# First loads in the order of use, the first two weight chunks multiplied slice by slice behind the norm, and a plan computed with new durations

### What is the reference?

```python
for l in range(DEPTH):                      # DEPTH = 2
    h = rms_norm(x, ffn1_norm[l])
    x = x + 0.5 * swiglu(h, ffn1_w_gate[l], ffn1_w_up[l], ffn1_w_down[l])   # D_FF = 2816
    h = rms_norm(x, mix_norm[l])
    z = h @ w_in[l]                         # 1536 columns for three mixers
    ...                                     # windowed attention, chunked gating, causal pooling
    x = x + jnp.concatenate([y_attn, y_gmlp, y_pool], axis=-1) @ w_out[l]
    h = rms_norm(x, ffn2_norm[l])
    x = x + 0.5 * swiglu(h, ffn2_w_gate[l], ffn2_w_up[l], ffn2_w_down[l])
return rms_norm(x, final_norm)

def swiglu(h, w_gate, w_up, w_down):
    return (jax.nn.silu(h @ w_gate) * (h @ w_up)) @ w_down
```

### What does the change do?

The first loads are put in another order: X tile 0, the weights of chunks 0 and 1, X tile 1, those of chunks 2 and 3, X tile 2, with X tiles 1 and 2 now in two halves each. The other X tiles, the constants and the first mixer weights wait until the eighth load of the weight ring has landed, instead of the fourth. In run 0 the chunks 0 and 1 go as a pair: for each slice k of h, as soon as it is scaled, two gate and two up matmuls. The scheduler's durations and lags are replaced, among them all lags between engines, the weight loads (at 164 instead of 140 KB in a us, landing 0.8 instead of 1.5 us later), the transposes and GpSimd's and ScalarE's operations; so the order on every engine is a new one for the whole kernel. The arithmetic stays.

```diff
-X_LANDS = {(0, 0): 9.5, (0, 1): 11.0, (1, 1): 16.5, (2, 1): 21.0, (3, 1): 36.0, (4, 1): 42.0, (5, 1): 48.0}
-HEAD_GATE = {0: (0, 0), 1: (0, 1), 2: (1, 1), 3: (1, 1)}
+X_LANDS = {(0, 0): 9.7, (0, 1): 12.5, (1, 0): 21.2, (1, 1): 23.7, (2, 0): 32.4, (2, 1): 35.0, (3, 1): 90.0, (4, 1): 96.0, (5, 1): 102.0}
+W_LANDS = {0: 15.5, 1: 18.5, 2: 26.7, 3: 29.7}
+HEAD_GATE = {0: (0, 0), 1: (0, 0), 2: (1, 0), 3: (1, 0)}
...
 def t_act(n, ap=0):
-    return 0.19 + 0.093 * ap + n / 1200.0
+    return 0.175 + 0.07 * ap + n / 1200.0
...
 def t_pool(n):
-    return 0.19 + n * 0.0017
+    return 0.19 + n * 0.0019
...
+LAG = {("pe", "act"): 0.3, ("pe", "dve"): 0.31, ("pe", "pool"): 0.3, ("pe", "sp"): 0.3,
+       ("act", "pe"): 0.22, ("act", "act"): 0.16, ("act", "dve"): 0.13, ("act", "pool"): 0.2, ("act", "sp"): 0.1,
+       ("dve", "pe"): 0.22, ("dve", "act"): 0.13, ("dve", "dve"): 0.16, ("dve", "pool"): 0.2, ("dve", "sp"): 0.1,
+       ("pool", "pe"): 0.18, ("pool", "act"): 0.12, ("pool", "dve"): 0.2, ("pool", "pool"): 0.18, ("pool", "sp"): 0.1,
+       ("sp", "pe"): 0.15, ("sp", "act"): 0.12, ("sp", "dve"): 0.15, ("sp", "pool"): 0.15, ("sp", "sp"): 0.1}
+ISSUE = {"pe": 0.0, "act": 0.06, "dve": 0.06, "pool": 0.03, "sp": 0.0}
+
+
+def lag(a, e):
+    return LAG.get((a.eng, e), 0.12)
...
-        ld.op = self.op("pool", kind, ld, 1.0, gate, [ld.old], lag=0.5,
+        ld.op = self.op("pool", kind, ld, 0.57 if kind == "load_gu" else 0.76, gate, [ld.old], lag=0.5,
                         nbytes=128 * 4096 if kind == "load_gu" else 128 * G * 512)
...
+    def gate_pair(self, run, ld0, ld1, q, t):
+
+        a0, a1 = run.tiles[t]
+        n = (a1 - a0) * 128
+        s = Step("lead", a0=a0, a1=a1, c=q, i=t, run=run)
+        banks, out = [], []
+        for j, ld in ((0, ld0), (1, ld1)):
+            u = Step("up", a0=a0, a1=a1, j=j, c=q, i=t, run=run, load=ld)
+            g = Step("gate", a0=a0, a1=a1, j=j, c=q, i=t, run=run, load=ld, up=u)
+            fg, fu, st = self.fbank.take(g), self.fbank.take(u), self.stm.take(u)
+            g.prevs, u.prevs = (fg, st), (fu, st, g)
+            banks += [fg, fu]
+            out.append((g, u, st))
+        s.prevs = tuple(x for g, u, st in out for x in (g, u))
+        o = None
+        for k in range(8):
+            after = [run.norm.steps["scale", t, k], o] + ([ld0.op, ld1.op] if k == 0 else [])
+            o = self.op("pe", "lead", (s, k), t_mm(n, 4), after, banks + [ld0.old, ld1.old])
+        for (g, u, st), ld, fg, fu in zip(out, (ld0, ld1), banks[0::2], banks[1::2]):
+            g.op = o
+            a = self.op("act", "silu", g, t_act(n), [o], [fg, st], table="silu")
+            u.op = self.op("dve", "hidden", u, t_dve(n), [a, o], [fu, st])
+            run.hid[q, u.j, t] = u
+            ld.users.append(u)
...
-                for j in range(j0):
+                paired = j0 and run.n == 0
+                if paired:
+                    self.gate_pair(run, lds[0], lds[1], q, t)
+                for j in range(2 if paired else 0, j0):
                     self.gate_up(run, lds[j], q, j, t)
             for j in range(j0, G):
...
-        ld.op = self.op("pool", kind, ld, 1.0, [self.fw_loads[3].op], [ld.old], lag=0.3, nbytes=128 * 4096)
+        ld.op = self.op("pool", kind, ld, 0.57, [self.fw_loads[7].op], [ld.old], lag=0.3, nbytes=128 * 4096)
...
-        x_free, table, left = 0.0, "", len(self.ops)
+        x_free, table, left = 0.0, TABLE["sqrt"], len(self.ops)
...
-                        o.ready = max(o.ready, a.fin + (0.06 if a.eng == o.eng else 0.12) + o.lag)
+                        o.ready = max(o.ready, a.fin + lag(a, o.eng) + o.lag)
...
-            free[e] = best + length
+            free[e] = best + length - ISSUE[e]
             if o.xpose:
-                x_free = max(x_free, best + 1.0) + 0.9
-                o.fin = x_free + 2.0
+                x_free = max(x_free, best + 1.0) + 0.5
+                o.fin = x_free + 1.6
             elif o.nbytes:
-                dma[e] = max(dma[e], best + 1.5) + o.nbytes / 140e3
-                o.fin = dma[e] + 1.5
+                dma[e] = max(dma[e], best + 1.5) + o.nbytes / 164e3
+                o.fin = dma[e] + 0.8
+                if isinstance(o.s, Load) and o.s.gate >= 0:
+                    o.fin = W_LANDS[o.s.gate]
             else:
-                o.fin = best + length + (0.2 if e == "pe" else 0.0)
+                o.fin = best + length
             for h in o.holds:
...
+            def lead(s, k):
+                n = (s.a1 - s.a0) * 128
+                if k == 0:
+                    for x in s.prevs:
+                        ff_bank(x)
+                    for x in s.prevs:
+                        q.wait_ge(fw_in[x.load.slot], x.load)
+                q.wait_ge(scaled, (s.run.norm, s.i, k))
+                for x in s.prevs:
+                    o = (0 if x.kind == "gate" else 1024) + k * 128
+                    ins = e.matmul(fb(x)[:, 0:n], lhsT=FW[:, x.load.slot, o:o + 128], rhs=H[:, k, s.a0 * 128:s.a1 * 128],
+                                   start=k == 0, stop=k == 7)
+                    if k == 7 and x.kind == "gate":
+                        ins.then_inc(gate_mm.sem, gate_mm.tick(x))
+                    elif k == 7:
+                        ins.then_inc(up_mm.sem, up_mm.tick(x))
...
             load_x(0, 0, 0, 4)
             load_x(0, 1, 4, 8)
-            load_x(1, 1, 0, 8)
-            load_x(2, 1, 0, 8)
-            q.wait_ge(fw_in[3], plan.fw_loads[3])
+            q.wait_ge(fw_in[plan.fw_loads[0].slot], plan.fw_loads[0])
+            load_x(1, 0, 0, 4)
+            load_x(1, 1, 4, 8)
+            q.wait_ge(fw_in[plan.fw_loads[2].slot], plan.fw_loads[2])
+            load_x(2, 0, 0, 4)
+            load_x(2, 1, 4, 8)
+            q.wait_ge(fw_in[plan.fw_loads[7].slot], plan.fw_loads[7])
```

More of the change, by code:

```diff
@@ L281, in __init__ @@
         self.land = {k: Op(-1, "", "x", k, 0.0, [], [], [], fin=v) for k, v in X_LANDS.items()}
-        self.xw = {(b, k): self.land[tile_at(XTILES, b), k // 4 if b < 3 else 1] for b in range(NB) for k in range(8)}
+        self.xw = {(b, k): self.land[tile_at(XTILES, b), k // 4 if b < 9 else 1] for b in range(NB) for k in range(8)}
         self.runs = [Run(n=i, tiles=fast_tiles(r["b0"], r["b1"]) if i in FAST else split_tiles(r["b0"], r["b1"], 4),
@@ L381, in norm_tile @@
         for k in range(5 if tail else 8):
-            h.op = self.op("dve", "scale", (h, k), t_dve(n), [o, copied, h.op], [bank])
+            h.op = self.op("dve", "scale", (h, k), t_dve(n) + 0.055, [o, copied, h.op], [bank])
             nm.steps["scale", ti, k] = h.op
@@ L602, in g_tile @@
             o = self.op("act", "vgelu", s, t_act(256), [s.op], [bank, s.up], table="gelu")
-            s.op = self.op("act", "vsquare", s, t_act(256) + 0.1, [o, last and last.up], [bank, s.up])
+            s.op = self.op("act", "vsquare", s, t_act(256), [o, last and last.up], [bank, s.up])
             steps.append(s)
@@ L608, in g_tile @@
         for s in steps:
-            s.op = self.op("dve", "vnorm", s, t_dve(256) * 1.2, [g.op, self.vng], [s.up])
+            s.op = self.op("dve", "vnorm", s, 0.6, [g.op, self.vng], [s.up])
         g.prev = s.op
@@ L634, in p_tile @@
             for h in range(2):
-                d = self.op("dve", "pdiff", (s, h), t_dve(no) * 1.3, [o, old and old.bd_op], [(ea, eb)[h]])
+                d = self.op("dve", "pdiff", (s, h), t_dve(no) * 1.12, [o, old and old.bd_op], [(ea, eb)[h]])
                 if o0 <= OWNB < a1:
@@ L656, in score @@
         o = self.op("dve", "s_top", s, t_dve(256), [o], [bank, sm])
[L657 to L660, removed]
+        o = self.op("dve", "s_min", s, 0.16, [o, self.sink], [sm])
+        o = self.op("dve", "s_sink", s, 0.16, [o], [sm])
+        o = self.op("act", "exp", s, 0.94, [o], [bank, e, sm], table="exp")
+        r = self.op("dve", "s_total", s, 0.16, [o], [sm])
         r = self.op("dve", "s_over", s, 0.18, [r], [sm])
         o = self.op("pool", "pnorm", s, t_pool(256), [o, r], [e, sm, pm])
-        o = self.op("sp", "xpose", s, 0.8, [o], [pm, pt], xpose=True)
-        s.op = self.op("pool", "mask", s, 2 * t_pool(256), [o, self.masks], [pt], lag=2.5)
+        o = self.op("sp", "xpose", s, 1.2, [o], [pm, pt], xpose=True)
+        s.op = self.op("pool", "mask", s, 1.32, [o, self.masks], [pt], lag=2.5)
         return s
@@ L764, in consts @@
     def consts(self, l):
-        old, pools, sps = None, [self.fw_loads[3].op], []
+        old, pools, sps = None, [self.fw_loads[7].op], []
         if l == 1:
@@ L811, in may_start @@
                 asked[id(h.ring)] = k + 1
-                ends = sorted(0.0 if c is None else max(x.fin for x in c.ops) + 0.12 for c in h.ring.held if c is None or c.left == 0)
+                ends = sorted(0.0 if c is None else max(x.fin + lag(x, o.eng) for x in c.ops) for c in h.ring.held if c is None or c.left == 0)
                 if len(ends) <= k:
@@ L844, in schedule @@
```

(22 more changed lines are left out.)

### What did one profiled run look like?

The page is one execution under the profiler, slowest core; times in us unless marked ns, Lnnn a source line. Parts: engine busy times, 40 slices in busy tenths (PEclk is TensorE's granted clock), DMA queues, the critical chain, the costliest instruction groups (busy, mean ns, idle before and its releaser), DMA issues.

```text
span 2373.7 us, 44193 instructions; the slowest of 8 cores (2357.6 to 2373.7 us)
## 1 busy us (share of the span) xinstructions
PE 2292.6 (97%) x13349; PEld 1213.2 (51%) x13349; DVE 1482.1 (62%) x2890; ACT 870.1 (37%) x1930; POOL 1051.3 (44%) x1310
## 2 busy tenths in 40 slices
PE   6999999999999999899999999999999999999997
PEld 3566666555555445454455445554454644544344
DVE  4633365876565774846664666657858479574666
ACT  4311155432155332333333333453324543233335
POOL 2200133663124563555545555335734166436663
PEclk9999999999999999999999999999999999999999
DMA  9544434444434445344443444444455355454554
GB/s 216 89 70 67 67 59 81 69 75 78 67 61 83 77 77 89 62 64 76 71 76 64 67 68 71 74 83 75 77 88 77 64 89 83 63 81 72 106 103 120
DMA packets 111590, 189.83 MB, mean 80 GB/s; under 512 B 44288, under 2 KB 78208, under 8 KB 110720
## 3 DMA queue, kind: packets, MB, share of 16 engines
q0 software_dynamic: 66640, 159.93, 42.1%
q1 hardware_dynamic: 44720, 27.08, 4.4%
HBM read 329.83 MB, written 8.39 MB: 142 GB/s over the span
## 4 chain that ended last, share of the span: by engine, by line
PE 88%; DMA 3%; DVE 3%; issue 2%; ACT 1%; POOL 1%; SPq 0%; DVEq 0%; POOLq 0%; ACTq 0%
PE PS L1285 35%; PE PS L1310 25%; PE PS L1317 14%; PE PS L1383 5%; PE PS L1455 5%; PE PS L1392 2%; DMA s_PTs<-s_Pm 2%; PE PS L1407 1%; DVE s_aT L1838 1%; DMA s_X<-xT 1%; PE PS L1421 1%; DMA s_FW<-wgu 0%; DVE s_QT L1801 0%; POOL s_accb L2150 0%; DVE s_X L1849 0%
## 5 line engine op out<-in xcount | busy, mean ns | idle before, releaser
L1285 PE MATMUL PS<-s_H,s_FW 128*128 128x512 bf16 (+2 forms) x5088 | 917.6, 336 | 3.6 <-DMA s_FW<-wgu 3.6
L1310 PE MATMUL PS<-s_aT,s_FW 128*128 128x512 bf16 (+3 forms) x3600 | 680.2, 344 | 4.1 <-DVE s_X L1849 3.8
L1285 PEld LDWEIGHTS PS<-s_H,s_FW 128*128 128x128 bf16 x5088 | 472.6, 98 | 410.8 <-issue 12.2
L1310 PEld LDWEIGHTS PS<-s_aT,s_FW 128*128 128x128 bf16 x3600 | 334.9, 98 | 312.1 <-issue 14.8
L1849 DVE SCALAR_TENSOR_TENSOR s_X<-PS,s_X 128x512 f32<-128x512 f32 (+3 forms) x656 | 380.6, 596 | 169.3 <-PE PS L1310 166.7
L1784 DVE TENSOR_TENSOR s_aT<-s_stm,PS 128x512 bf16<-128x512 f32 (+2 forms) x318 | 182.0, 573 | 184.2 <-PE PS L1285 177.9
L2070 POOL DMA_DIRECT2D s_FW<-wgu x176 | 99.7, 567 | 336.7 <-PE PS L1310 218.8
L2075 POOL DMA_DIRECT2D s_FW<-wdn x128 | 94.8, 740 | 340.5 <-PE PS L1285 234.7
L1589 ACT ACTIVATE s_sqb<-s_X 128x768 bf16<-128x768 f32 (+2 forms) x176 | 132.9, 775 | 245.3 <-DVE s_X L1849 118.2
L1536 ACT ACTIVATE s_stm<-PS 128x512 f32<-128x512 f32 (+1 forms) x198 | 111.2, 561 | 274.8 <-PE PS L1285 268.1
L1766 DVE SCALAR_TENSOR_TENSOR s_stm<-s_stm,PS 128x512 f32<-128x512 f32 (+1 forms) x198 | 126.8, 640 | 102.7 <-ACT s_stm L1536 101.4
(11 more groups left out here) (107 smaller groups left out, 2504.4 us busy)
## 6 DMA issues: line engine op xcount, KB each, us to landing
s_FW<-wgu POOLq DMA_DIRECT2D x176, 512.0 KB, 5.5
s_FW<-wdn POOLq DMA_DIRECT2D x64, 384.0 KB, 4.6
s_FW<-wdn POOLq DMA_DIRECT2D x64, 320.0 KB, 4.3
s_MW<-win POOLq DMA_DIRECT2D x24, 512.0 KB, 5.6
s_MW<-wout POOLq DMA_DIRECT2D x16, 512.0 KB, 5.5
s_X<-xT SPq DMA_DIRECT2D x5, 1536.0 KB, 16.1
out<-s_X SPq DMA_DIRECT2D x6, 768.0 KB, 4.7
out<-s_X SPq DMA_DIRECT2D x6, 512.0 KB, 3.5
```

The source lines that it names most:

```text
L1285: ins = e.matmul(fb(s)[:, 0:n], lhsT=FW[:, s.load.slot, o + k * 128:o + (k + 1) * 128], rhs=H[:, k, s.a0 * 128:s.a1 * 128], start=k == 0, ...
L1310: ins = e.matmul(fb(s)[:, 0:n], lhsT=FW[:, s.load.slot, w0 + j * 128:w0 + (j + 1) * 128], rhs=aT[:, j, l0:l0 + n], start=j == 0, stop=j == ...
```

### How fast was the old version?

| what | before |
|---|---|
| median of 3 executions | 2376.47 us (2374.76 to 2378.37) |
| the profiled execution | 2375.28 us |
| its span on the slowest core | 2373.7 us (cores 2357.6 to 2373.7) |
| TensorE busy | 2292.6 us, 97% of the span |
| VectorE, GpSimd, ScalarE busy | 1482.1, 1051.3, 870.1 us |
| TensorE busy in the first fortieth of the span | six tenths, nine or more in nearly all others |

### What happened to the run time?

Run time went up by 0.54%.

The changed kernel is slower: 1.0054 of the kernel before, with a 95% interval of 1.0034 to 1.0074, which is about 13 us. Three executions took 2386.69, 2388.15 and 2391.12 us, beside a median of 2375.61 us for the kernel before (four executions; the 2376.47 further up is the median of three of them). The profiled execution took 2388.15 us, its slowest core (core 5) 2386.6 us.

A forecast was written before the change was run, and what follows sets the result against it. The prediction took TensorE in the start to be bound by its own fixed order. From 2376.5 us it took 13 for the earlier fifth chunk, added 1.5 for slow-clocked matmuls and took 1 for better durations: 2364 us, range 2351 to 2376.

The forecast's parts named there:

- the path through the start: First 66 us: X tile 2's landing, norm, pair, then weights would start chunk five at 53 instead of 66.50, 13 us earlier.
- now without X beside it: Start: chunk five's weights, loaded after the pair with no X travelling beside them, would land 5.5 us later, at 53.
- tile 0 of the first two chunks can follow the slices from about 19.0 us: Start: tile 0's matmuls of the first two chunks would follow the scaled slices of h and end near 25 us.
- The landing: Start: X tile 2, now last of the bytes that had all landed by 33.67 before, was put at 35 us.
- tile 0 took 10.3 us from its last X to its last scaled slice: Start: tile 0's norm duration, applied to X tile 2 landing at 35, would have it scaled by 45.5 us.
- The weights: Start: the fifth chunk's weights, loaded after the pair, would take 5.5 us by the page's median and land at 53.
- the re-ordering of the rest: Beyond 70 us: same work newly ordered on every engine, better durations saving 1 us, uncertain by 8 either way.
- The strongest way to a slower end: Beyond 70 us: the new order doubles TensorE's 33 us of idle, giving about 2397 us; slower was given 0.09.

### Why was the prediction wrong?

The change was forecast to save 12 us, nearly all in the first 66 us; it cost about 13. The step that failed is the path through the start: the fifth chunk was to begin at 53 us instead of 66.50, and it began at 70.85. The path took a landing, a norm, a pair and a load one after the other, and each was put too short; behind it a wait for down weights, 7.5 to 11.5 us on every core, was not foreseen at all. Two causes make up the loss, of some 6 us (X tiles 3 to 5 moved behind the eighth weight load) and some 8 us (the pair of chunks); the chained first loads with the new plan (0.9995 of the kernel before) and the new plan alone (1.0001) cost nothing.

- **X tiles 3 to 5 were moved into a busier stretch: the loss behind 70 us.** The prediction took their move only as relief for the fifth chunk's weights ("now without X beside it") and did not ask where the 4.5 MB would go instead. Before, they travelled from about 34 us on while TensorE had four chunks in its buffers and the ring asked for nothing until 55.68; one chunk paid with a wait of 3.62 us. This is the first weight load behind the four chunks in the timeline of the kernel before:

```profile
55.68 0.57 POOL L2070 DMA_DIRECT2D s_FW<-wgu  x1
```

  Behind the eighth weight load they go out at 77.01 us, when the ring turns over steadily, and the down weights issued at 81.06 reach TensorE only at 107.53. Every core waits 7.5 to 11.5 us there, and the slow-clocked matmuls behind the wait add 2.7 us (14.53 against 11.86). With X tiles 3 to 5 (and three small constants of their queue) alone put back behind the fourth weight load, the waits for down weights are gone and the ratio falls from 1.0054 to 1.0029.

  X is not all that stands ahead of that load. The first mixer weights and constants were put behind the eighth weight load too, and 1344 KB of them went out from 77.12 us on GpSimd's own queue, ahead of the down weights. X had landed by 97.4 us; from 98 to 108 us GpSimd's queue filled the DMA engines nearly alone (101% of their time, the other queue 6%). With X back these loads still went out late and no core waited, so they don't make the wait by themselves; X late with them early was not tried.

- **The pair: the loss ahead of 70 us.** The step "tile 0 of the first two chunks can follow the slices from about 19.0 us" asked only when h is ready. It is, from about 18.1 us on (the scalings start at 17.52), but the weights are not: the pair starts at 21.60 us, and at 28.95 with the pair added to the kernel before with the new plan. Its price was not seen at all: it fills all four accumulator banks and hands them over at once, so TensorE stops at every change between pair and single chunks, 1.30 + 1.45 + 0.30 + 0.97 + 2.68 = 6.70 us in all on the slowest core of the kernel that had the pair as its only addition to the new plan (in the changed kernel 0.66, 1.58, 0.98 and 0.30, 3.5 us). The pair added alone to the kernel with the new plan takes it from 1.0001 to 1.0034, and taken out of the changed kernel with X early, from 1.0029 to 0.9995: about 8 us both times. The stops are most of that and not all: with the pair added alone, idle time up to 110 us grew by 6.2 us on the median core, and the order of everything behind changed with it too.

- **X tile 2 was put at 35 us, 45.5 for its norm, 47 for its pair and 53 for the fifth chunk; it landed in two halves at 39.1 and about 41.0, and the rest came at 55.96, 62.59 and 70.85.** Of the 17.85 us missing, 6.0 are the landing, 4.4 the norm, 5.1 the pair and 2.3 the weights of the fifth chunk. This is the changed kernel's timeline of the start:

```profile
10.16 1.27 POOL L2132 DMA_DIRECT2D s_FW<-wgu  x2 [9.46 <-DMA s_X<-xT]
...
17.52 4.29 DVE L1929 SCALAR_TENSOR_TENSOR s_H<-s_X,s_cvec,PS 128x384 bf16<-128x384 f32 x8
21.60 4.69 PE L1348 MATMUL PS<-s_H,s_FW 128*128 128x384 bf16 x20 [7.51 <-DMA s_FW<-wgu]
24.95 1.58 ACT L1651 ACTIVATE s_sqb<-s_X 128x768 bf16<-128x768 f32 x2 [10.21 <-DMA s_X<-xT]
...
39.11 1.57 ACT L1651 ACTIVATE s_sqb<-s_X 128x768 bf16<-128x768 f32 x2 [3.80 <-DMA s_X<-xT]
...
40.59 0.47 ACT L1596 ACTIVATE s_stm<-PS 128x384 f32<-128x384 f32 x1
...
41.02 1.58 ACT L1651 ACTIVATE s_sqb<-s_X 128x768 bf16<-128x768 f32 x2
41.16 0.55 DVE L1846 TENSOR_TENSOR s_aT<-s_stm,PS 128x384 bf16<-128x384 f32 x1 [3.94 <-ACT s_stm L1596]
41.63 3.23 DVE L1929 SCALAR_TENSOR_TENSOR s_H<-s_X,s_cvec,PS 128x384 bf16<-128x384 f32 x6
...
41.97 1.44 PE L1348 MATMUL PS<-s_H,s_FW 128*128 128x384 bf16 x4 [0.66 <-DVE s_aT L1846]
...
50.90 5.36 PE L1328 MATMUL PS<-s_H,s_FW 128*128 128x384 bf16 x32 [1.58 <-ACT s_stm L1596]
...
54.30 1.66 DVE L1929 SCALAR_TENSOR_TENSOR s_H<-s_X,s_cvec,PS 128x384 bf16<-128x384 f32 x3
...
57.23 5.36 PE L1348 MATMUL PS<-s_H,s_FW 128*128 128x384 bf16 x32 [0.98 <-DVE s_aT L1846]
62.82 1.05 POOL L2132 DMA_DIRECT2D s_FW<-wgu  x2 [36.36 <-PE PS L1348]
62.90 5.36 PE L1328 MATMUL PS<-s_H,s_FW 128*128 128x384 bf16 x32 [0.30 <-ACT s_stm L1596]
```

  The landing: X tile 1 waits for the weights of chunk 0, the weights of chunks 2 and 3 for the first half of X tile 1, and X tile 2 for the weights of chunk 2, so X tile 1 lands at 24.95, where 17.56 was seen before, and the first half of tile 2 at 39.11, where tile 2 was there at 26.02 in the kernel before. The plan had been told 32.4, so it put the squares of tile 2 ahead of a silu of tile 0 on ScalarE; the silu came at 40.59, the product on VectorE behind it at 41.16, and the remaining six scalings of tile 1, ready long before, at 41.63. One late landing held three engines, because their orders are fixed. In sum the chain costs nothing here, however: chained loads without the pair are at 0.9995.

  The norm: "tile 0 took 10.3 us from its last X to its last scaled slice" is not what the kernel before shows. These are its lines:

```profile
12.53 1.58 ACT L1589 ACTIVATE s_sqb<-s_X 128x768 bf16<-128x768 f32 x2 [1.20 <-DMA s_X<-xT]
...
22.71 2.57 DVE L1856 RECIPROCAL PS<-PS 128x384 f32<-128x384 f32 x1 [1.52 <-ACT PS L1596]
25.19 2.63 DVE L1867 SCALAR_TENSOR_TENSOR s_H<-s_X,s_cvec,PS 128x384 bf16<-128x384 f32 x5
```

  Five slices were scaled by 21.19 us; the other three came behind the next tile's reciprocal, between 25.19 and 27.82, mixed with two of the next tile. So the norm took 14 to 15 us in that fixed order, and 10.3 is what eight scalings in a row would give. Tile 2 took 14.9 us in the changed kernel (41.02 to 55.96), again with other work between its scalings.

  The weights: 5.5 us is the median of single loads. The pair frees two buffers at once, the two loads go out together at 62.82 us, and the first is used at 70.85, 8.0 us later, though the DMA engines had stood empty.

- **Right was** that the re-ordering of the rest brings next to nothing (I said 1 us, uncertain by 8): the new plan alone is at 1.0001. The strongest way to a slower end named that re-ordering, and it was not the one that came.

The Trainium skill, in "DMA: Bandwidth & Descriptors", section "Queues, rings and completion order", says that each DMA engine takes turns between the queues that have work for it, a packet at a time. The trace fits that: from 85 to 95 us the changed kernel's slowest core moved 235 packets (2.67 MB) of X's queue and 229 packets (0.14 MB) of GpSimd's, nearly one for one at very unequal bytes; the order of the packets is in no row here. The down weights, issued 4 us behind X, take 26 us to the end of the wait.

What stays open: the pair's stops are shown with their releasers, but a pair that leaves a bank free was not tried. The profiled slowest cores differ between kernels, so sizes are taken from the ratios and from ranges over all cores. They are sizes for the slowest core: averaged over the cores of the executions in the ratios, the changed kernel is about 15 us longer than the one before, with X tiles 3 to 5 early 5 us longer, and 1 us shorter without the pair too, so there the late X is worth about 10 us and the pair about 6. Which of the two is the larger is not shown.

### What carries over to other kernels?

Before a load is put off, look where it will land: here it was cheaper in a stretch where the buffers of the steady stream were full and little else was asked of the DMA engines, even though that was early; between 42 and 64 us the changed kernel's DMA engines stood empty, and then 4.5 MB met the running ring. Before a start is made to follow the norm slice by slice, ask whether the weights are there before h, and what stands still when all accumulators are handed over at once. A duration read from a trace holds for the order that it was read in: a chain of five scalings, a pause and three more isn't eight in a row. A fixed order computed from landing times is as good as the times: measure them in the kernel that has the new loads, not the old.

### What was not expected of the hardware?

The first weight loads are slow for their bytes. These are windows of the changed kernel (columns as above): first the two loads of 512 KB alone, then X tile 1, then nothing.

```profile
15.00:20.00 5.00, 0.00 (x0) 0.00 (x0) 4.90 (x6) 0.00 (x0) 0.00 (x0) 0.74 0.97 136
20.00:25.00 5.00, 3.40 (x14) 1.71 (x15) 1.80 (x4) 0.05 (x1) 0.00 (x0) 0.58 0.94 286
...
42.00:64.00 22.00, 19.14 (x107) 10.62 (x108) 12.84 (x21) 6.45 (x10) 1.05 (x2) 0.94 0.00 1
```

With weights alone in flight the DMA engines are 97% busy at 136 GB/s; with X they move 286 GB/s at 94%. So a count of bytes puts the landings too early: in these two windows a megabyte of weights holds the engines about twice as long as one of X. Why, no run here shows. The four first weight loads took 6.4 to 10.4 us to land, 8.4 in the median, against 5.5 over the whole kernel. The Trainium skill's fit for one load from GpSimd ("DMA: Bandwidth & Descriptors", section "Anatomy of one DMA — SWDGE (gpsimd) path": 2.0 us plus the bytes at 436 GB/s) gives 3.2 us as an estimate for 512 KB; here, where all eight cores load at once, the quickest load of that size from GpSimd into the ring took 4.9 us.
